# One trunk layer of a diffusion backbone: first stages reordered, with w_in in column blocks, B and C in 4 KB rows, and twelve table buffers

### What does this kernel compute?

```python
def trunk_layer(x, cond, h0_r, h0_i, p):
    sh1, sc1, g1, sh2, sc2, g2 = adaln(cond, p["w_ada"], p["b_ada"])   # silu(cond) @ w_ada + b_ada
    h = rms_norm(x, p["norm1_g"]) * (1.0 + sc1) + sh1
    proj = h @ p["w_in"]
    u_s5 = proj[..., :D_S5]                                            # 768 columns
    u_f = proj[..., D_S5:D_S5 + D_FNET]                                # 256 columns
    gl = jax.nn.sigmoid(proj[..., D_S5 + D_FNET:])                     # 2048 columns
    y_s5, st_r, st_i = s5_branch(u_s5, h0_r, h0_i, ..., p["b_re"], p["b_im"], p["c_re"], p["c_im"], ...)
    y_f = fourier_branch(u_f)
    merged = gl[..., 0, :] * (y_s5 @ p["w_proj_s5"]) + gl[..., 1, :] * (y_f @ p["w_proj_f"])
    x = x + g1 * (merged @ p["w_out"])
    h = rms_norm(x, p["norm2_g"]) * (1.0 + sc2) + sh2
    x = x + g2 * moe(h, ...)
```

### What was edited?

Block 0 of the modulation is loaded first, its bias beside it rather than as a piece of the ring. `w_in`'s first 1024 columns come as four blocks of 256 columns (1 MB each), where four pieces of 256 of its rows came before; `u_chunk(0)` waits for the first block alone and takes `hT` piece by piece. B and C lie on 96 partitions in 4 KB rows, where they lay on 48 in 8 KB rows; C is loaded behind the first block of `w_in`, on SyncE's queue, and its transposes stand behind `u_chunk(1)`. Twelve table buffers replace four, so that the first twelve tables are made ahead of their sums. Blocks 1 and 2 of the modulation and `z_rows` move behind the last sums, between the gates; the ring there has five slots. VectorE computes B's units 2 and 3 ahead of C's units 1 to 3, and the addition of `d_skip` to the lag kernels becomes a matmul.

```diff
-        BT = at(o_T, 2048).rearrange("p (s q r n) -> p s q r n", s=4, q=2, r=2)
+        N_BT = 12
+        BT = at(o_A + 6144, 512 * N_BT).rearrange("p (s q r n) -> p s q r n", s=N_BT, q=2, r=2)
...
-        items = ada_items[0:KC + 1] + [("in", 0, c) for c in range(4)] + ada_items[KC + 1:] + [("gate", 0, n) for n in range(8)]
-        slot_of = [n % 8 for n in range(KC + 1)] + [1, 2, 3, 4] + [(5, 6, 7, 0)[n % 4] for n in range(2 * (KC + 1))] + [
-            (1, 2, 3, 4, 0)[n % 5] for n in range(8)]
+        items = [("ada", 0, c) for c in range(KC)] + [("in", 0, n) for n in range(4)]
+        items += [("ada", 1, c) for c in range(6)] + [("gate", 0, 0), ("ada", 1, 6), ("ada", 1, 7)]
+        for n in range(1, 4):
+            items += [("gate", 0, n), ("ada", 2, 2 * n - 2), ("ada", 2, 2 * n - 1)]
+        items += [("gate", 0, 4), ("ada", 2, 6), ("gate", 0, 5), ("ada", 2, 7), ("gate", 0, 6), ("gate", 0, 7)]
+        slot_of = list(range(KC)) + [n % W_SLOTS for n in range(len(items) - KC)]
...
-        B_rows = [at(o_B, 2048, slice(r * DQ, r * DQ + DQ)) for r in range(2)]
-        C_rows = [at(o_B + 2048, 2048, slice(r * DQ, r * DQ + DQ)) for r in range(2)]
-        B_both, C_both = [at(o_B + 2048 * k, 2048, slice(0, 2 * DQ)) for k in range(2)]
+        B_rows, C_rows = [[at(o_B + 1024 * (2 * k + r), 1024, slice(0, 2 * DQ)) for r in range(2)] for k in range(2)]
...
-                    if before and before[-1][0] == "ada":
-                        sp.wait_ge(ring_used, ada_items.index(before[-1]) + 1)
-                    elif before and before[-1][0] == "in":
-                        sp.wait_ge(z_mm, NT)
-                    elif before:
-                        sp.wait_ge(gl_mm, 2 * before[-1][2] + 2)
+                    if before:
+                        was, b0, n0 = before[-1]
+                        if was == "ada":
+                            sp.wait_ge(ring_used, KC * b0 + n0 + 1)
+                        elif was == "in" and n0 < 3:
+                            sp.wait_ge(u_mm, 2 * n0 + 2)
+                        elif was == "in":
+                            sp.wait_ge(z_mm, NT)
+                        else:
+                            sp.wait_ge(gl_mm, 2 * n0 + 2)
...
+                        n0 = 256 * c + (1024 if kind == "gate" else 0)
+                        src = i["w_in"][0].rearrange("(p c) n -> p c n", c=KC)[:, :, n0:n0 + 256]
...
+                    if items[n] == ("in", 0, 0):
+                        for r, name in enumerate(("c_re", "c_im")):
+                            sp.dma_start(C_rows[r], i[name][0].rearrange("d g h n -> (d g) (h n)")).then_inc(s_c, 16)
+                    elif items[n][0] == "ada" and items[n][1] and items[n][2] == KC - 1:
+                        bias(items[n][1])
...
-                for r, name in enumerate(("b_re", "b_im")):
-                    act.dma_start(B_rows[r], i[name][0].rearrange("d (q a) n h -> (d q) (a n h)", a=2)).then_inc(s_b, 16)
-                for r, name in enumerate(("c_re", "c_im")):
-                    act.dma_start(C_rows[r], i[name][0].rearrange("d (q a) h n -> (d q) (a h n)", a=2)).then_inc(s_c, 16)
...
+                for r, name in enumerate(("b_re", "b_im")):
+                    act.dma_start(B_rows[r], i[name][0].rearrange("d g n h -> (d g) (n h)")).then_inc(s_b, 16)
...
-                transposed(0)
-                transposed(1)
                 pe.wait_ge(s_csil, 2)
                 ada(0, 0)
+                ada_bias(0)
                 ada(0, 1)
+                param_rows()
+                ada(0, 2)
                 for k in range(4):
                     turns(k)
-                ada(0, 2)
-                param_rows()
                 ada(0, 3)
-                for k in range(4, 8):
-                    turns(k)
+                pe.wait_ge(ct_ok, 4)
+                transposed(0)
                 ada(0, 4)
-                pe.wait_ge(ct_ok, 8)
+                transposed(1)
+                ada(0, 5)
                 transposed(2)
-                for c in range(5, KC + 1):
-                    ada(0, c)
+                ada(0, 6)
+                ada(0, 7)
...
                 def u_chunk(f):
+                    if f % 2 == 0:
+                        arrived(("in", 0, f // 2))
                     mid_free("u", f)
-                    for c in range(KC):
-                        ins = nc.tensor.matmul(mid_bank("u", f)[:, 0:TOK], w_a[c][:, f * P:(f + 1) * P], hT[:, c, :],
-                                               start=c == 0, stop=c == KC - 1)
+                    w = w_in_block(f // 2)
+                    for n, c in enumerate((0, 4, 1, 5, 2, 6, 3, 7)):
+                        if f == 0:
+                            pe.wait_ge((hT_act, hT_dve)[n % 2], n // 2 + 1)
+                        ins = nc.tensor.matmul(mid_bank("u", f)[:, 0:TOK], w[:, c, P * (f % 2):P * (f % 2) + P], hT[:, c, :],
+                                               start=n == 0, stop=n == KC - 1)
                     ins.then_inc(u_mm, 1)
...
                 u_chunk(0)
-                ada(1, 0)
-                ada(1, 1)
-                ada(1, 2)
                 u_chunk(1)
+                for k in range(4):
+                    turns(4 + k)
+                    table(k)
                 by_chunk(0)
-                ada(1, 3)
-                ada(1, 4)
+                table(4)
+                table(5)
                 u_chunk(2)
+                by_chunk(1)
                 turned(0)
-                by_chunk(1)
-                ada(1, 5)
-                ada(1, 6)
+                table(6)
+                table(7)
+                by_chunk(2)
+                table(8)
                 turned(1)
-                by_chunk(2)
-                ada(1, 7)
-                ada(1, 8)
+                table(9)
                 turned(2)
-                unit_groups(0, NG // 2)
+                table(10)
+                table(11)
                 pe.wait_ge(cpad_ok, 2)
                 for f in range(3):
                     lag_kernels(f)
+                for n in range(NG // 2):
+                    sums(n)
                 u_chunk(3)
-                ada(2, 0)
-                ada(2, 1)
-                ada(2, 2)
                 u_chunk(4)
                 by_chunk(3)
-                ada(2, 3)
-                ada(2, 4)
                 u_chunk(5)
+                by_chunk(4)
                 turned(3)
-                by_chunk(4)
-                ada(2, 5)
-                ada(2, 6)
+                by_chunk(5)
                 turned(4)
-                by_chunk(5)
-                ada(2, 7)
-                ada(2, 8)
                 turned(5)
+                table(NG // 2)
+                for n in range(NG // 2, NG):
+                    if n == 3 * NG // 4 - 1:
+                        pe.wait_ge(bp_ok, 4)
+                        for f in range(3, FT):
+                            lag_kernels(f)
+                    if n + 1 < NG:
+                        table(n + 1)
+                    sums(n)
+                pe.wait_ge(uc_ok, 2 * FT)
                 for j in range(NT):
                     z_rows(j)
-                unit_groups(NG // 2, NG)
-                for f in range(3, FT):
-                    lag_kernels(f)
-                for m in range(16):
+                    ada(1, j)
+                for c in range(NT, 6):
+                    ada(1, c)
+                gates(0)
+                gates(1)
+                ada(1, 6)
+                ada(1, 7)
+                ada_bias(1)
+                for n in range(1, 4):
+                    gates(2 * n)
+                    gates(2 * n + 1)
+                    ada(2, 2 * n - 2)
+                    ada(2, 2 * n - 1)
+                gates(8)
+                gates(9)
+                ada(2, 6)
+                gates(10)
+                gates(11)
+                ada(2, 7)
+                ada_bias(2)
+                for m in range(12, 16):
                     gates(m)
...
+                dve.wait_ge(xT_mm, NT)
+                for c in range(4, KC):
+                    for r, src in enumerate((x_turned(c, 0), x_sample_turned(c))):
+                        ins = ts(hT[:, c, P * r:P + 2 * P * r], src, gs1[:, r, c:c + 1], mod[:, r, 0, c:c + 1], ALU.mult, ALU.add)
+                    ins.then_inc(hT_dve, 1)
...
                 for u in range(4):
                     cp_start(u)
                 cp_rest(0)
-                cp_rest(1)
-                for f in range(3):
-                    lag_zero(f)
                 dve.wait_ge(bt_T, NG // 2)
+                dve.wait_ge(kk_mm, 3)
                 bp_unit(2)
                 bp_unit(3)
+                cp_rest(1)
                 cp_rest(2)
                 cp_rest(3)
-                for f in range(3, FT):
-                    lag_zero(f)
                 dve.wait_ge(v_ok, NG)
+                dve.wait_ge(kk_ok, FT)
```

(144 more changed lines are left out.)

133 lines of the change are left out of this document (60 added, 73 removed).

### Where does the old version spend its time?

How to read it: one execution, slowest core, us unless ns; L and a number is a source line. 1 busy time by engine, 2 the same in 40 slices (tenths; PEclk the granted TensorE clock), 3 DMA queues, 4 the chain that set the end, 5 groups by cost and what they waited for, 6 DMA issues and landing times.

```text
span 957.9 us, 14252 instructions
## 1 busy us (share of the span) xinstructions
PE 883.4 (92%) x5616; PEld 479.2 (50%) x5616; DVE 423.7 (44%) x1107; ACT 195.3 (20%) x426; POOL 7.7 (1%) x7
## 2 busy tenths in 40 slices
PE   1779999999998999999989999899899899989984
PEld 1435768655675555466544354255245236336432
DVE  4599896897022143256243232232233232232237
ACT  4124325101223100251120221110211211211212
POOL 0000000000000000000000000000000000000003
PEclk9779999999998999999999999999999999999998
DMA  9995136120416703012999999999999999999991
GB/s 261 396 370 222 50 129 221 45 88 1 157 56 270 288 1 132 0 67 119 423 421 416 425 427 426 426 426 426 427 426 426 415 425 426 426 426 419 388 415 73
DMA packets 50087, 272.50 MB, mean 284 GB/s; under 512 B 5729, under 2 KB 14343, under 8 KB 21535
## 3 DMA queue, kind: packets, MB, share of 16 engines
q1 hardware_dynamic: 48706, 267.31, 68.5%
q10 hardware_dynamic: 1312, 4.25, 1.4%
HBM read 268.30 MB, written 3.24 MB: 283 GB/s over the span
## 4 chain that ended last, share of the span: by engine, by line
PE 56%; DMA 8%; ACT 2%; DVE 2%; issue 1%; SPq 1%; DVEq 0%
PE bank L1576 17%; PE bank L1615 8%; PE bank L1552 7%; PE bank L1597 6%; DMA sb<-w 4%; PE bank L1443 4%; DMA sb_W<-w 3%; PE bank L1429 3%; PE bank L1412 2%; PE bank L1466 2%; PE bank L1500 1%; PE bank L1433 1%; DVE sb L1961 1%; SPq L1132 1%; PE bank L1460 1%
## 5 line engine op out<-in xcount | busy, mean ns | idle before, releaser
L1576 PE MATMUL bank<-sb 128*32 128x512 f32 (+2 forms) x1312 | 190.4, 611 | 12.1 <-DMA sb<-w 6.4
L1576 PEld LDWEIGHTS bank<-sb 128*32 128x32 f32 (+2 forms) x1312 | 56.3, 116 | 111.9 <-issue 111.0
L1597 PE MATMUL bank<-sb 128*32 128x512 f32 (+2 forms) x552 | 87.4, 596 | 4.7 <-ACT sb L1719 4.7
L1552 PE MATMUL bank<-sb_Y,sb_ST 128*128 128x512 f32 x312 | 83.1, 415 | 5.4 <-DVE sb L2148 2.4
L719 PE MATMUL bank<-early 128*128 128x384 f32 x256 | 82.8, 486 | 0.0
L1961 DVE TENSOR_TENSOR sb<-sb,bank 128x512 f32<-128x512 f32 x78 | 53.6, 688 | 62.3 <-PE bank L1552 61.2
L1615 PE MATMUL bank<-sb_S,sb_H 128*128 128x512 f32 (+1 forms) x336 | 74.3, 380 | 0.9 <-DVE sb L1961 0.9
L1552 PEld LDWEIGHTS bank<-sb_Y,sb_ST 128*128 128x128 f32 x312 | 54.3, 190 | 39.7 <-DVE sb L1961 13.9
L1615 PEld LDWEIGHTS bank<-sb_S,sb_H 128*128 128x128 f32 x336 | 59.2, 188 | 18.2 <-issue 6.0
L2065 DVE TENSOR_TENSOR sb_Y<-bank,sb_Y 128x512 fp32r<-128x512 f32 x52 | 36.0, 692 | 67.8 <-ACT sb_Y L1724 67.8
L719 PEld LDWEIGHTS bank<-early 128*128 128x128 f32 x256 | 48.6, 190 | 33.9 <-issue 0.2
(11 more groups left out here) (293 smaller groups left out, 1033.1 us busy)
## 6 DMA issues: line engine op xcount, KB each, us to landing
sb<-w SPq DMA_DIRECT2D x161, 1024.0 KB, 17.6
sb_W<-w SPq DMA_DIRECT2D x31, 1024.0 KB, 19.6
sb<-w_ada SPq DMA_DIRECT2D x15, 1024.0 KB, 7.9
early<-w_in SPq DMA_DIRECT2D x12, 1024.0 KB, 11.1
early<-w_ada SPq DMA_DIRECT2D x9, 1024.0 KB, 24.9
sb<-w_out SPq DMA_DIRECT2D x1, 4096.0 KB, 18.0
sb<-ada_dram SPq DMA_DIRECT2D x6, 512.0 KB, 15.5
early<-w_proj_s SPq DMA_DIRECT2D x1, 2560.0 KB, 15.8
```

The costliest lines, as they stand in the source:

```text
L1552: ins = nc.tensor.matmul(bank[m % 2][:, :], ST[:, p, j * P:(j + 1) * P], YR[:, x, p % 2, 512 * h:512 * h + 512], start=p == ps[0] and x == ...
L1576: ins = nc.tensor.matmul(bank[2 + p % 2][c0:c0 + w, :], XT[:, c, P * p + c0:P * p + c0 + w], gate_up_weights(units)[:, :, c, :], start=c = ...
L1597: ins = nc.tensor.matmul(bank[y_bank[p][h]][c0:c0 + w, :], hidT[:, f, c0:c0 + w], down_weights(units)[:, f, 512 * h:512 * h + 512], start= ...
```

### What were the times without the change?

| what | us |
|---|---|
| median time of three runs | 965.37 |
| time of the profiled execution | 959.69 |
| its span (first to last instruction) | 957.9 |
| TensorE busy in 0 to 60 us | 30.13 of 60 |
| TensorE busy in 60 to 75, 105 to 120, 120 to 135 us | 15.00 of 15 each |
| TensorE busy in 75 to 90, 135 to 150, 150 to 165 us | 13.06, 14.84, 14.83 of 15 |
| TensorE busy in 180 to 240 us | 60.00 of 60 |
| DMA busy share in 20 to 60 us | 1.02 |

### What happened to the run time?

Run time went up by 1.8%.

The changed kernel took 981.37 us (median of four runs, 980.42 to 984.52), the kernel before 965.62 us beside it (960.45 to 966.55). The ratio is 1.0184, 95% interval 1.0158 to 1.0211: slower, by 15.8 us if the two medians are subtracted and by 17.8 us if the ratio is taken.

The account below looks back on a forecast made before the run. TensorE was taken to bound the touched stages from 54 us on. The terms -9 + 4 + 6 + 2 + 5 - 3 = +5 us, taken as +2.6 for overlapping waits, gave 968 us, range 953 to 980.

Parts of the forecast that it names:

- The two wait terms: TensorE's waits in the new order: about 6 us ahead of table 6 and about 5 us for pieces behind z.
- The bound: Stages touched from 54 us on: TensorE bounds them, so only the first u_chunk's start and added waiting move the end.
- Table 6 waits because VectorE waits for C's transposes: Cpad waits for C's transposes, now behind two u_chunks; unit 1 ends late and table 6 waits some 6 us.
- The ring runs dry behind z: Behind z, slot 3 frees only when z is done; a piece lands in 7.9 us: about 5 us of waiting.
- The earlier start: First u_chunk: some 4 us earlier from part-loads, another 4 to 6 from C and bias leaving the queue; gain about 9.
- Allowing for waits that overlap I take +2.6: Final step of the sum: the terms' +5 us, within 1%, lowered to +2.6 us because waits may overlap.
- TensorE's work "hardly changes": TensorE's total work stays nearly the same, but C's transposes move from idle time into the busy stretch: 4 us back.
- The second half without fillers: The second half's transposes, without ada between them, cost about 2 us.
- Old waits that go: Waits that the old order had give 3 us back.
- The way in which the time could have ended faster: If B and C in 48 rows slowed block 0's pieces: start gains 15 us, near 953 us; over 1% faster 0.24.

### Why was the prediction wrong?

The forecast was 968 us, within 1%, with a range up to 980; the kernel took 981.37 us, 1.8% slower. The main cause of the outcome is two waits of TensorE that the new order makes, and the lower clock behind each of them. The first, ahead of the seventh table (table 6), is for unit 1 of B's powers, which VectorE computes behind Cpad, the product of C with a constant pattern; the second, behind z (`z_rows`), is for weights that come late through the ring of slots. With unit 1 computed ahead of Cpad, which takes away the first, the kernel ran at 1.0084 of the one before; with the gates' first weights ahead in the ring, which takes away the second, at 1.0097; with both at 0.9999 (0.9982 to 1.0016), where the change as it stands measured 1.0184. The two waits account for the whole net loss; what else the change won and cost nearly cancels.

The forecast saw both waits, and its mechanism for the first was right. The step that failed is the sum: the forecast's own terms came to +5 us, and the gates ended 21.3 us later than before. The two wait terms (6 + 5 us) left out the slow work behind each wait and measured 9.6 + 10.0 us by the timelines; the start, put at 9 us of gain, gave 5.07, because TensorE's own list was late; 5.8 us of longer TensorE work had been put at nothing; and half of the sum was then taken off for an overlap that did not come.

Point by point:

- **The bound.** That TensorE bounds the stretch from the first u_chunk to the last gate, and that only its start and the waits in it can move the end, held in the main: that stretch grew by 26.4 us, the part behind it by 0.9 us. Added work of TensorE moved the end too (below).
- **Table 6 waits because VectorE waits for C's transposes.** Put at 6 us. The mechanism was right: VectorE idled 12.25 us for the copies of C's transposes, unit 1 ended at 85.52 us, and TensorE waited 8.08 us. The term lacked the slow matmuls behind the wait (tables 6 and 7 at 1.97 us instead of 1.09), at 0.64 of the full clock over the next 4.3 us. Measured in all: 9.6 us by the timelines, 1.00% by the ratio.
- **The ring runs dry behind z.** Put at 5 us. The place was right, the reason half right: the forecast blamed the slot that z holds. With z moved back ahead of the sums the kernel stayed at 1.0176 and waited 5.94 us all the same, because five slots full of pieces of about 1 us give TensorE 4.5 us of work while the next pieces travel. With the gates' first block brought forward in the ring, and z left behind the sums, the waits went. Here too the clock was left out: the first two gates took 13.26 us instead of 10.59. Measured in all: 10.0 us by the timelines, 0.87% by the ratio.
- **The earlier start.** Put at 9 us, measured 5.07. Taking hT in slices and waiting for one block of w_in gave its part: u_chunk began 1.06 us after hT's work did (47.81 us), where it had been 4.79. The other 4 to 6 us, from C and the bias leaving the queue, came to 1.34 us (hT's work began at 47.81 us, where it had begun at 49.15). The transfers were not what held it up: the last three pieces of block 0 landed 26.1 us after their issue, where it had been 34.3. From 26.97 us on TensorE's own list was late. B's transposes took 7.75 us in 128 instructions, where the 8 KB rows had allowed 16 instructions and 3.03 us. With them made twice, the first u_chunk began 6.6 us later still (one run). Part of the 7.75 us looks like the low clock: the like instructions for C, later, took 1.07 us for 32, which makes 4.3 us for 128. B's are read with a stride and C's are not, and no run tells the two apart.
- **"Allowing for waits that overlap I take +2.6".** This step took half of a sum of +5 away with no row behind it, and it failed: no overlap shows. The two gains, taken alone, come to 1.87%, and taken together to 1.85%, each good to 0.3 to 0.5%. Here two waits one after the other on the engine that sets the end added up.
- **TensorE's work "hardly changes".** It grew by more than C's 4 us (4.3 measured). The lag kernels (`lag_kernels`) took 16.2 us instead of 12.5, with one matmul more for each and their runs cut from 96 instructions to 32, and the gates, z and ada took 2.1 us more in shorter runs. These 5.8 us had no term. They are read from the two timelines and were not tried by themselves.
- **The second half without fillers.** The waits there were put at 2 us; they were 0.19 and 0.25 us, and one of 0.25 us had stood in the old order.
- **Old waits that go.** Put at 3 us, measured 3.4 with the slow matmuls behind them.

The way in which the time could have ended faster, that B and C in 48 rows had slowed block 0's pieces, may have had its condition met and did not pay: the last three pieces landed some 8 us sooner after their issue (whether from the new rows or from C's later place was not tried), and from 26.97 us to the first u_chunk no transfer ended a wait of TensorE any more. Yet the start gained only 5 us, where 15 had been put, since TensorE's own list had become the longer one.

### What carries over to other kernels?

On the engine that sets the end, price a wait with the slow work behind it: here a wait of 8.1 us cost 9.6 in all, and waits of 6.1 us cost 10. Before moving small pieces of work from between the steps of a chain to its end, count what the ring of buffers then holds in microseconds of work, not in slots: here five pieces of 1 us ran dry while the next transfer travelled, and one piece of 10 us among them was enough. And when a transfer is to come earlier, see whether the engine that uses it will be ready: here the weights came 8 us sooner and the start 5. When a load or a transpose is moved back, look in the list of every engine for the step that waits for it and what is queued behind that step; moving one such step recovered 1% here.

### What did the runs show of the hardware that was not expected?

A granted clock of 1.00 in a view need not mean that the engine ran at full speed. The view gives 1.00 for the first 35 us of the changed kernel, yet a piece of ada took 1.93 us at 34.65 and the same piece of work 1.07 us at 38.03.

```profile
20.00:35.00 15.00, 11.04 (x147) 1.00 1.01 378
35.00:45.00 10.00, 9.28 (x68) 1.00 1.08 278
```

The trace's own list of clock levels settles it: its first entry is full speed from 37.57 us on, so ahead of that the view shows 1.00 with no record behind it. The Trainium skill, "TensorE: Matmul & The Clock Gate", section "Seeing it yourself", warns that the trace's events of the clock have been seen to be unreliable. This case's rows do not show that: the first entry, at 37.57 us, stands where like pieces become fast. With B's transposes made twice the first entry stands at 45.04 us, and there too like pieces turn fast: 1.41 us for the piece at 44.28, 1.06 us for the one at 46.71. Where no entry stands yet, the durations of like instructions are the only witness. Later in the span the two agree as well: in the run with unit 1 ahead of Cpad, the granted clock of 157 to 163 us is 0.50, and the pieces of ada in it take 1.93 and 1.94 us.

```profile
157.00:163.00 6.00, 3.87 (x16) 0.50 1.04 392
163.00:176.00 13.00, 12.28 (x36) 0.84 0.75 288
```
